# Twelve-stage network on one core: weights split in place, small loads moved to GpSimd's queue, stage changes rewoven

**Trace summary.** The page is one execution under the profiler, slowest core; times in us unless marked ns, Lnnn a source line. Parts: engine busy times, 40 slices in busy tenths (PEclk is TensorE's granted clock), DMA queues, the critical chain, the costliest instruction groups (busy, mean ns, idle before and its releaser), DMA issues.

```text
span 2129.8 us, 30156 instructions
## 1 busy us (share of the span) xinstructions
PE 1958.6 (92%) x13026; PEld 1776.3 (83%) x13026; DVE 1153.8 (54%) x1292; ACT 882.4 (41%) x1121; POOL 40.5 (2%) x61
## 2 busy tenths in 40 slices
PE   7899999879999787999979999989988997998998
PEld 5779987768998676999778899789968986888996
DVE  4465445546554466654546654555455855545553
ACT  3444433523442353443245444244435444435442
POOL 0000000000000000000000000000000000000000
PEclk9899999989999889999989999999999998999999
DMA  7535554424654632555463455455536323634552
GB/s 241 189 99 198 184 192 138 168 93 135 205 188 164 186 125 79 195 181 181 156 217 119 148 189 186 151 188 179 182 128 217 119 96 123 213 114 157 182 186 79
DMA packets 245963, 344.60 MB, mean 162 GB/s; under 512 B 9581, under 2 KB 211949, under 8 KB 245830
## 3 DMA queue, kind: packets, MB, share of 16 engines
q1 hardware_dynamic: 244816, 341.95, 48.3%
q10 hardware_dynamic: 918, 0.63, 0.1%
q0 software_dynamic: 96, 0.08, 0.0%
HBM read 341.51 MB, written 1.13 MB: 161 GB/s over the span
## 4 chain that ended last, share of the span: by engine, by line
PE 73%; DVE 12%; ACT 7%; DMA 4%; issue 3%; POOL 1%; SPq 1%; POOLq 0%; ACTq 0%; DVEq 0%
PE bank L417 38%; PE bank L427 30%; DVE w_lo L1407 3%; ACT w_hi L1003 3%; DMA w_raw<-a_w_qkv 2%; PE bank L450 1%; DVE resid L1470 1%; ACT a_p L1053 1%; DMA w_raw<-c_w_qkv 1%; DVE work L1465 1%; DVE xT_lo L1420 1%; ACT c_p L1053 1%; DVE xT_lo L1413 1%; ACT xT_hi L1007 1%; PE bank L634 1%
## 5 line engine op out<-in xcount | busy, mean ns | idle before, releaser
L1407 DVE TENSOR_TENSOR w_lo<-w_raw,w_hi 128x2048 fp32r<-128x2048 f32 (+1 forms) x309 | 697.2, 2262 | 666.7 <-ACT w_hi L1003 666.7
L1003 ACT ACTIVATE w_hi<-w_raw 128x2048 fp32r<-128x2048 f32 (+1 forms) x309 | 581.5, 1890 | 504.2 <-PE bank L427 224.1
L417 PE MATMUL bank<-xT_hi,w_hi 128*128 128x256 f32 x2496 | 720.8, 289 | 5.7 <-ACT b_rs L1007 5.7
L417 PE MATMUL bank<-xT_lo,w_hi 128*128 128x256 f32 x2496 | 714.0, 286 | 0.0
L417 PE MATMUL bank<-xT_hi,w_lo 128*128 128x256 f32 x2496 | 713.5, 286 | 0.0
L417 PEld LDWEIGHTS bank<-xT_hi,w_hi 128*128 128x128 f32 x2496 | 487.4, 195 | 17.0 <-issue 7.8
L417 PEld LDWEIGHTS bank<-xT_lo,w_hi 128*128 128x128 f32 x2496 | 487.7, 195 | 0.2
L417 PEld LDWEIGHTS bank<-xT_hi,w_lo 128*128 128x128 f32 x2496 | 486.9, 195 | 0.0
L427 PE MATMUL bank<-w_hi,xT_hi 128*128 128x256 f32 (+2 forms) x656 | 228.8, 349 | 55.7 <-DVE w_lo L1407 43.8
L427 PE MATMUL bank<-w_lo,xT_hi 128*128 128x256 f32 (+2 forms) x656 | 222.8, 340 | 0.0
L427 PE MATMUL bank<-w_hi,xT_lo 128*128 128x256 f32 (+2 forms) x656 | 222.2, 339 | 0.0
(11 more groups left out here) (255 smaller groups left out, 1552.9 us busy)
## 6 DMA issues: line engine op xcount, KB each, us to landing
w_raw<-ffn_w_gate_up SPq DMA_DIRECT2D x88, 1024.0 KB, 5.1
w_raw<-ffn_w SPq DMA_DIRECT2D x66, 1024.0 KB, 5.1
w_raw<-ffn_w_down SPq DMA_DIRECT2D x44, 1024.0 KB, 4.8
w_raw<-a_w_qkv SPq DMA_DIRECT2D x24, 1024.0 KB, 5.8
w_raw<-w_in SPq DMA_DIRECT2D x18, 1024.0 KB, 5.0
w_raw<-b_w_in SPq DMA_DIRECT2D x12, 1024.0 KB, 5.2
w_raw<-c_w_qkv SPq DMA_DIRECT2D x12, 1024.0 KB, 5.5
w_raw<-a_w_o SPq DMA_DIRECT2D x8, 1024.0 KB, 4.7
```

The source lines that it names most:

```text
L417: last = pe.matmul(psum[:, m, :], w[wi][:, t, m * P:(m + 1) * P], aT[ai][:, k0 + t, :], start=t == 0 and i == 0, stop=t == tiles - 1 and i ...
L1003: act.activation(w_hi[k % SPLIT][:, 0:units[k][1] * units[k][2]], raw_of(k), ACT.Copy).then_inc(hi_done, 1)
L1407: dve.tensor_tensor(w_lo[k % SPLIT][:, 0:size], raw_of(k), w_hi[k % SPLIT][:, 0:size].bitcast(F32), ALU.subtract).then_inc(lo_done, 1)
```

**Timings so far.**

| what | value |
|---|---|
| time, median of 3 runs (lowest to highest) | 2131.95 us (2129.82 to 2133.33) |
| profiled execution: its time, its span | 2131.61 us, 2129.8 us |
| TensorE busy; mean granted clock | 1958.6 us (92%); 0.96 |
| VectorE busy, ScalarE busy, GpSimd busy | 1153.8, 882.4, 40.5 us |
| one upper half (ScalarE, L1003), one lower half (VectorE, L1407), mean | 1890 ns, 2262 ns |
| one 1 MB load of `w_raw`, issue to landing, median by source | 4.7 to 5.8 us |
| chain that ended last: TensorE, VectorE, ScalarE, DMA | 73%, 12%, 7%, 4% of the span |
| TensorE in 169 to 347 us (inside f0) | 178.00 us busy of 178, clock 1.00 |
| TensorE in 1200 to 1370 us (inside f3) | 170.00 us busy of 170, clock 1.00 |

**Computes.**

```python
h = x
for i in range(4):            # mixers: band attention, gated linear, differential attention, band attention
    h = layer_norm(DN_ALPHA * h + mixer_i(h), ln1_g[i], ln1_b[i])
    g, u = split(h @ ffn_w_gate_up[i])
    h = layer_norm(DN_ALPHA * h + (silu(g) * u) @ ffn_w_down[i], ln2_g[i], ln2_b[i])
# second block, RMS norms before and after each part
h = h + 0.5 * rms(swiglu(rms(h, pre), w1, w3, w2), post)          # f4
h = h + rms(merged(dsa_attention, short_conv) @ w_out, post)      # dsa
h = h + rms(cross_attention(rms(h, pre), rms(mem, mem_g)), post)  # x
h = h + 0.5 * rms(swiglu(rms(h, pre), w1, w3, w2), post)          # f5
```

**Modification.**

- Seven places hold a weight unit; the raw unit and its lower half share one place (VectorE writes the difference over the raw values), and there are six places for upper halves. A load waits until TensorE has used the unit seven back, a split until it has used the unit six back.
- The relative-position rows are no longer formed by a product with a selection matrix but by transposes of the table and copies in reverse order. Bias tiles are stored once for the 256 widest offsets instead of once per block of rows, which halves the number of bias loads.
- All small loads are issued by GpSimd: bias rows, tables, gains, gain columns, the memory of the second block.
- The closing holds four units instead of three where the next stage begins with an RMS norm; the next input is turned after the first of them; norms signal by halves; splits of the next stage's units stand between the two row blocks' norms.
- The first unit of a0 (256 rows of weights) becomes two of 128 rows each, so that a0 opens with five units; x is loaded in turn with the units. The output leaves in quarters.
- To make room, `score`, `pT`, `mem` of dsa and `v` of the attention stages lie over other tiles; the memory's squares and scaling are done later, the scaling on ScalarE.

```diff
-RAW = 3
-SPLIT = 4
-TAIL = 3
+SLOTS_W = 7
+SPLIT = 6
...
-        raw = [sbuf(f"w_raw{i}", [P, UNIT]) for i in range(RAW)]
+        with ExitStack() as scope:
+            raw = [sbuf(f"w_raw{i}", [P, UNIT], scope=scope) for i in range(SLOTS_W)]
+        w_lo = [sbuf(f"w_lo{i}", [P, UNIT], F32R) for i in range(SLOTS_W)]
         w_hi = [sbuf(f"w_hi{i}", [P, UNIT], F32R) for i in range(SPLIT)]
-        w_lo = [sbuf(f"w_lo{i}", [P, UNIT], F32R) for i in range(SPLIT)]
...
-                a.bias = sbuf(f"{name}_bias", [P, A_H, 3 * P], scope=scope)
+                a.bias = sbuf(f"{name}_bias", [P, A_H, S], scope=scope)
...
-        def units_qkv(w):
-            units_rows(w, D, 2 * D)
+        def units_qkv(w, halved):
+            for k in range(0, halved, P):
+                unit(w, k, P, 2 * D, D)
+            units_rows(w, D, 2 * D, halved)
...
+        def opens(s):
+            return 5 if s == 0 else 4
...
+        def tail_of(s):
+            return 4 if s + 1 in PRE_GAIN else 3
...
             for n in range(count):
                 src, tiles, cols = units[n]
-                if n >= RAW:
-                    sp.wait_ge(hi_done, n - RAW + 1)
-                    sp.wait_ge(lo_done, n - RAW + 1)
-                sp.dma_start(raw_of(n).rearrange("p (t c) -> p t c", c=cols), src).then_inc(raw_full[n % RAW], 16)
-                if n == RAW - 1:
-                    for name in COLUMNS:
-                        sp.dma_start(gain_col[name][:, :], ins[name]).then_inc(cols_in, 16)
-                if n in at:
-                    stage_loads(at[n])
+                if n in (0, 2):
+                    b = n // 2
+                    sp.dma_start(resid[:, b, :], x_rows[:, b, :]).then_inc(x_in[b], 16)
+                if n >= SLOTS_W:
+                    sp.wait_ge(unit_used, n - SLOTS_W + 1)
+                sp.dma_start(raw_of(n).rearrange("p (t c) -> p t c", c=cols), src).then_inc(raw_full[n % SLOTS_W], 16)
...
             def turn_input(s, b):
...
                 for q in range(2):
+                    if s:
+                        pe.wait_ge(*dve_did.at("normed", s, b, q))
...
-                        if c == 1 and u == total - 1:
-                            if s < 11:
-                                turn_input(s + 1, 0)
+                        if c == 1 and u == total - tail + 1 and s < 11:
+                            turn_input(s + 1, 0)
...
             def closing(s, n, total, begun=0, psums=acc_T, between=nothing_between):
-                for u in range(begun, total - TAIL):
+                tail = tail_of(s)
+                for u in range(begun, total - tail):
                     lo_to(n + u + SPLIT)
-                lo_to(n + total - TAIL + SPLIT - 1)
+                lo_to(n + total - tail + SPLIT - 1)
                 for b in range(NB):
                     for c in range(2):
                         if (b, c) == (1, 1) and s < 11:
                             turn_lo(s + 1, 0)
+                            if tail == 4:
+                                lo_to(n + total + 2)
...
-                lo_to(n + total - 1 + SPLIT)
+                lo_to(n + total + 3)
...
         def pool_program(pool):
+            def bias_rows(key, dst, order):
+                for slot, head0, dims in order:
+                    src = bass.AP(tensor=ext_dram[key].tensor, offset=head0 * REL, ap=[[1, P], *dims, [1, S]])
+                    pool.dma_start(dst[:, slot, :], src).then_inc(bias_in[key], 16)
...
+            def stage_loads(s):
+                a, name = arena[s], STAGES[s]
+                if s and name[0] != "f":
+                    pool.wait_ge(unit_used, base[s])
+                if name in ("a0", "a1"):
+                    bias_rows(name, a.bias, order_a)
...
+            def norm_gains(s):
+                if s:
+                    pool.wait_ge(*dve_did.at("gains_free", s - 1))
...
             for s, name in enumerate(STAGES):
+                norm_gains(s)
+                stage_loads(s)
```

More of the change, by code:

```diff
@@ L109, in build_program @@
         pool_did = Signal(semaphore("pool_did"))
-        raw_full = [semaphore(f"raw_full{i}") for i in range(RAW)]
+        raw_full = [semaphore(f"raw_full{i}") for i in range(SLOTS_W)]
         ident_in = semaphore("ident_in")
@@ L163, in qkv_of @@
             a.kT = sbuf(f"{name}_kT", [P, 2, 2, S], scope=scope)
-            a.v = sbuf(f"{name}_v", [P, NB, D], scope=scope)
+            a.v = work
         def arena_a(name):
@@ L195, in arena_c @@
             with ExitStack() as scope:
-                a.bias = sbuf("c_bias", [P, C_H, 3 * P], scope=scope)
+                a.bias = sbuf("c_bias", [P, C_H, S], scope=scope)
                 soft_of(a, "c", scope)
+                turned_p_of(a, "c", scope)
                 a.aT = [sbuf(f"c_oT_{x}", [P, KD, S], F32R, scope) for x in ("hi", "lo")]
@@ L231, in arena_x @@
                 soft_of(a, "x", scope)
+                turned_p_of(a, "x", scope)
             return a
@@ L236, in build_program @@
             arena[s] = (arena_ffn if name[0] == "f" else arena_a)(name) if name[0] in "fa" else arena_b() if name == "b" else arena_c()
[L237 to L240, removed]
+        arena[9] = arena_dsa()
+        arena[10] = arena_x()
+        mem = arena[9].mem
         arena[11] = arena_ffn("f5")
@@ L251, in units_cols, with units_rows @@
                 unit(w, 0, rows, c0 + c * 256, 256)
-        def units_rows(w, rows, c0=0):
-            for k in range(0, rows, 2 * P):
+        def units_rows(w, rows, c0=0, row0=0):
+            for k in range(row0, rows, 2 * P):
                 unit(w, k, 2 * P, c0, D)
-        def units_qkv(w):
-            units_rows(w, D, 2 * D)
+        def units_qkv(w, halved):
+            for k in range(0, halved, P):
+                unit(w, k, P, 2 * D, D)
+            units_rows(w, D, 2 * D, halved)
             for g in range(4):
@@ L306, in build_program @@
         base[len(STAGES)] = count
+        def opens(s):
+            return 5 if s == 0 else 4
         def raw_of(n):
-            return raw[n % RAW][:, 0:units[n][1] * units[n][2]]
+            return raw[n % SLOTS_W][:, 0:units[n][1] * units[n][2]]
         def split_of(n):
             _, tiles, cols = units[n]
-            return [x[n % SPLIT][:, 0:tiles * cols].rearrange("p (t c) -> p t c", c=cols) for x in (w_hi, w_lo)]
+            return [x[:, 0:tiles * cols].rearrange("p (t c) -> p t c", c=cols) for x in (w_hi[n % SPLIT], w_lo[n % SLOTS_W])]
         def reversed_block(ap):
@@ L326, in input_rows @@
             return work[:, b, :] if s in PRE_GAIN else resid[:, b, :]
[L329 to L333, removed]
-        def sync_program(sp):
[L337 to L388, removed]
@@ L390, in sync_program @@
+        ext = {"a0": flat_work[0:A_H, 0:REL], "a1": flat_work[0:A_H, REL:2 * REL], "c": flat_work[0:C_H, 2 * REL:3 * REL]}
+        sel_c = flat_work[0:T5_N, 3 * REL:4 * REL]
+        tab_a = {f"a{j}": gain_b[:, 48 * j:48 * j + 48].rearrange("p (t n) -> p t n", n=A_H) for j in range(2)}
+        tab_c = gain_b[0:T5_N, 96:96 + C_H]
+        ext_half = {"a0": 6, "a1": 7, "c": 3}
+        def tail_of(s):
+            return 4 if s + 1 in PRE_GAIN else 3
+        def sync_program(sp):
             x_rows = ins["x"].rearrange("o (b p) d -> p (o b) d", p=P)
@@ L412, in tensor_program @@
+            for b in range(NB):
+                for c in range(2):
+                    sl = slice(512 * c, 512 * c + 512)
+                    sp.wait_ge(*dve_did.at("normed", 12, b, c))
+                    sp.dma_start(out_rows[:, b, sl], resid[:, b, sl]).then_inc(out_done, 16)
+            sp.wait_ge(out_done, 64)
         def tensor_program(pe):
@@ L467, in opening, with closing @@
             def opening(s, aT, psums, second):
-                n = base[s]
-                for u in range(4):
-                    if u == 3:
+                n, last = base[s], opens(s) - 1
+                k0 = [sum(units[n + i][1] for i in range(u)) for u in range(last + 1)]
+                for u in range(last + 1):
+                    if u == last:
                         second()
                     pe.wait_ge(lo_done, n + u + 1)
-                    mm = rows(0, aT, n + u, 2 * u, psums[0], u == 0, u == 3)
+                    mm = rows(0, aT, n + u, k0[u], psums[0], u == 0, u == last)
                 mm.then_inc(*pe_did.tell("opened", s, 0))
                 x_ready(s, 1)
-                for u in range(4):
-                    rows(1, aT, n + u, 2 * u, psums[1], u == 0, u == 3).then_inc(unit_used, 1)
-            def closing(s, aT, n, total, psums, ready, banks_free, begun=0, left=None, between=()):
+                for u in range(last + 1):
+                    rows(1, aT, n + u, k0[u], psums[1], u == 0, u == last).then_inc(unit_used, 1)
+            def closing(s, aT, n, total, psums, ready, banks_free, done=(), between=()):
                 between = list(between)
-                left = dict(left or {})
```

(142 more changed lines are left out.)

178 lines of the change are left out of this document (77 added, 101 removed).

**Predicted.** TensorE was taken to bound the long middle of every feed-forward stage, with gains only around stage changes. The terms 28 + 16 + 3 - 8 + 12 = 51 us took 2131.95 to 2081 us, range 2056 to 2110 us.

**After the run.** Faster: a run takes 4.3% less time than it did.

The new kernel takes 2037.62 us (median of 4 runs, 2035.79 to 2046.67), the one before 2131.67 us beside it. The ratio is 0.957, with a 95% interval of 0.954 to 0.960: 94 us less.

The account below looks back on a forecast made before the run.

Parts of the forecast that it names:

- 12 us of clock: Two worst stage changes, clock at 0.83 and 0.87 of full speed: about half of a 24 us shortfall comes back, 12 us.
- 28 us of the 43.8 us of waits for split weights: TensorE's waits for lower halves around stage changes: about 28 of 43.8 us go, as more units are split ahead.
- The queue: 16 of 24.4 us: SyncE's queue behind small loads, late weights of stage c, late keys and logits: 16 of 24.4 us of waits go.
- The start: 3 us: Start of the kernel: halved first units and x loaded in turn give 3 us.
- New waits: 8 us: Loss set against the gains: bias rows through GpSimd and splits ahead of other ScalarE and VectorE work, 8 us.
- The way to the other side: GpSimd's loads run singly at 5.54 us, logits late, about 20 us lost in a0 and a1 each: 2150 us; slower: 0.09.

**Why the prediction was wrong.**

The prediction was 2081 us in a range of 2056 to 2110 us; measured are 2037.6 us, below the range. It had the direction right, and it named the largest wait that the change removes, but it made the effects of that wait too small. Its sum was 39 us of idle time and 12 us of clock; measured are 60.8 us and 35.0 us.

**Main cause of the gain.** ScalarE and VectorE split weights and also form the norms at a change of stage. Before the change one unit of the next stage was split when the norms began, and TensorE ran out of work in the middle of them, up to 6.7 us at a time. With six places for upper halves two or three units are ready. Shown by: with four places the kernel took 2113.0 us instead of 2037.6; with all seven and six places but splits of the next stage capped as four places would, 2103.4 us, and TensorE's waits for lower halves were back at 46.1 us (3.0 in the new kernel, 49.2 before). The gain also needs the free SyncE queue: with the small loads back on SyncE the kernel took 2078.3 us. The closing is not needed: with that of before put back alone it took 2039.2 us.

**The term that failed most: 12 us of clock.** The prediction summed the lost clock of two windows, around the changes to c and a1, and took half: 12 of 24 us. The half was right and the base too small. By the mean granted clocks of the profiles, 0.960 and 0.977, the whole run before was short of (1 - 0.960) x 2129.8 = 85 us of full-speed time and the new one of (1 - 0.977) x 2034.0 = 47 us, so 38 of 85 us came back; TensorE's busy time fell by 35.0 us. In windows of 5 us over the trace of before, the clock falls below 1.00 at nine of the eleven changes of stage, and also inside the mixers; in the new kernel it falls at one change, from dsa to x, and inside the mixers. By these windows the shortfall at the changes went from 32 to 10 us. At the change from f3 to f4 the granted clock of before went from 1.00 through 0.82 to 0.50 after TensorE had been busy for only 0.48 us of 5, and stood at 0.66 in the next window with TensorE busy throughout; in the new kernel it stays at 1.00 through a wait of 1.5 us. The Trainium skill, page "TensorE: Matmul & The Clock Gate", part 1, says that the gate knows two states, 1.2 and 2.4 GHz, and returns to the lower one when the engine idles; the windows agree (0.50 and 1.00, with mixtures between).

**The second term that failed: 28 us of the 43.8 us of waits for split weights.** The prediction took only part of them because refills still run at most seven units ahead of TensorE. With a second line that it did not count, these waits were 49.2 us, and 46.2 us of them went. The number of units loaded ahead is seven before and after; what changed is the number already split. The capped kernel shows it: its loads run seven ahead like the new kernel's, and it waits 46.1 us. At the change from f3 to f4 VectorE formed no lower half for 23 us before the change, and what counts is the stock when such a stretch begins: one unit before, two or three after. With five places instead of six the kernel took 2066.1 us. Measured between the long runs of products of neighbouring feed-forward stages, two ready units then sufficed around mixer b (333.5 for 333.4 us), but around c and a1 they cost 6.9 and 3.2 us, and one ready unit instead of two before the RMS norm of f4 cost 6.6 us (198.7 for 192.1 us between the long runs of products in f3 and f4).

**The queue: 16 of 24.4 us.** The prediction held that weights came late behind small loads in SyncE's queue, and that this made the keys and logits late. These waits fell from 24.4 to 2.8 us, 21.6 won, but the cause named is not what keeps them away: with the small loads back on SyncE the same waits are 2.9 us, and with four places and the closing of before put back too they are 1.9 us. What removed them is, as far as is known, among the parts that stayed in both kernels (seven places in one queue of loads, half the bias loads, tables formed otherwise), and which one stays open. The queue itself costs other waits. With six places, putting the small loads back costs 41 us: weights land late, VectorE stands at their splits, and TensorE waits 20.7 us in three pieces for value copies behind them. With four places the same queue costs next to nothing: in the stretches around b, c and a1 3.4 us, where it cost 35.6 us with six. So the gains are not terms to be added. A reading that fits is that a late weight unit shows only where TensorE would otherwise have had work.

**The start: 3 us.** The stretch up to the long run of products in f0 won 14.1 us. Of these 7.0 us are the late logits of a0, which the prediction had counted with the queue, and 6.7 us waits for lower halves, which it had counted with the splits. The part that it gave to the start, halved first units and x in turn, cannot be told apart: TensorE's wait for x fell only from 5.6 to 5.0 us. With four places, no halved unit, the old closing and the small loads on SyncE the stretch still takes 181.8 us, 8.6 less than before. This goes with what stayed in that kernel: tables turned instead of multiplied, x loaded in turn, half the bias loads, seven places for loads. It is also the largest piece of the 23 us that remain in that kernel.

**New waits: 8 us.** Idle time fell by 60.8 us where the removed waits come to 46.2 + 21.6 + 0.6 (for x) = 68.4 us, so 7.6 us are new. The size held. Softmax waits grew by 7.8 us, which fits splits that stand ahead of other work of VectorE, though no run isolates it; TensorE has no wait for a bias row in the trace.

**The way to the other side, GpSimd's queue one load after another at 5.54 us.** It did not happen. GpSimd's issue of a bias load takes 0.73 us on average, and the loads overlap: eight are issued in 5.8 us, and one takes 7.1 us (median) from issue to landing. The lines of GpSimd in the kernel after (count, then busy us and mean ns):

```profile
L1952 POOL DMA_DIRECT2D a_bias<-ext_a x16 | 11.6, 734 | 0.0
...
L1985 POOL DMA_DIRECT2D gain_g<-ln_g x8 | 4.6, 580 | 18.8 <-DVE resid L1442 14.2 <-DMA ext_c<-work 4.7
L1986 POOL DMA_DIRECT2D gain_b<-ln_b x8 | 4.3, 535 | 0.0
```

The 5.54 us were the time to landing of one small transfer, which is a delay and not a price per load.

**What to carry to other kernels.**

Where the engines that prepare operands are called away at a change of stage, count the operands that stand ready when they leave, not the buffers that are loaded: one place less for split units cost 28 us here, two less 75 us. Take the lost clock from the mean granted clock of the whole run, not from the two worst stretches. And keep the queue that feeds the main stream free of loads that wait for something, above all once the buffers are deep enough that TensorE would otherwise have work. To find what a part is worth, look for the waits that it was meant to remove in a run without it: the late keys and logits stayed away there, so they had another cause.

**What the runs showed of the hardware.**

The clock's share of a loss depends on how the idle time is spread. With four places TensorE idled 49.6 us more than in the new kernel and its busy time rose by 28.0 us; with the cap 41.3 and 26.0 us; with five places 17.2 and 15.1 us; with the small loads on SyncE 39.5 us of idle but only 9.3 us of busy time. The last two kernels have the same mean granted clock, 0.970, and so nearly the same shortfall, although the idle time of one rose more than twice as much. The largest waits differ too: with the small loads on SyncE three waits make 20.7 us, with four, capped or five places those for lower halves are 10 to 15 waits of up to 6.8 us. What a single wait costs in clock, by its length, was not isolated.
